# First prompt scores and spread queries between the halves of the second compression layers, and sampled values that wait for each copy where it is read

## The chip, the cores and the metric

The kernel runs on one NeuronCore of a Trainium2 chip. The metric is the device time of one execution in microseconds (us), and lower is better. The engines are TensorE (PE, with its weight loads as PEld), VectorE (DVE), ScalarE (ACT), GpSimd (POOL) and SyncE (SP). Each runs its own instructions in order and waits for the others on semaphores.

## The reference

Two layers of a decoder trunk for a prompt of 512 tokens and eight sampled sequences of four tokens each, all in 32-bit floats. In every layer a recurrent group (RG-LRU) and a sparse attention group read one projection of the normed input, their outputs are concatenated and projected, and a gated feed-forward with a short convolution follows. What matters here is the attention, which has three branches:

```
kc = _compress(cmp_rows[:, :, 0], cmpk_pe, cmpk_w1, cmpk_b1, cmpk_w2)      # keys, likewise the values vc
    # gelu(chunks @ w1 + b1) @ w2: two layers over chunks of 32 rows with stride 16
s = einsum(q_c, kc) * scale; p_cmp = softmax(s); o_cmp = p_cmp @ vc        # compressed branch
idx = top_k(blocks of 64 rows, by the sum of p_cmp over the query group, 16)
o_slc = softmax(q_r @ gathered keys) @ gathered values                     # selected branch
o_win = softmax(q_r @ last 512 keys) @ their values                        # window branch
o = gates[0] * o_cmp + gates[1] * o_slc + gates[2] * o_win
```

The prompt's tokens attend to the prompt. Each sampled sequence attends to its own past of 2048 rows, which lie in paged caches, and to its own new rows.

## The kernel before

The tokens of both groups (512 + 32 = 544) are kept transposed, 128 features on the partitions. A layer runs: input projection, recurrence, compression of the eight caches and of the prompt, attention, output projection, feed-forward. Every engine's program is written out by hand, and the order of the attention's work is a list `plan` (lines 343 to 383) that TensorE, VectorE and ScalarE each walk through, taking the parts that are theirs.

**Compression** (`compress`, line 512). There are nine units, the prompt's (`cmpp`) second to last and the last sampled sequence's last. For each unit TensorE makes a product for the keys (v = 0) and one for the values (v = 1), lines 525 to 541. VectorE combines them (L1918 to L1920), ScalarE applies the GELU (L1476), and TensorE multiplies by the second layer's weights (`compress2`, line 558), again one half for the keys and one for the values; `second_layer` on VectorE (line 2106) copies the two results away (L2119 and L2122; for the prompt L2125 and L2129, after a replicated copy of the hidden layer, L2110). The second layer of a unit stands on TensorE behind the next unit's first product. At the last unit the first scores of the prompt (`prompt_scores(l, 0)`, 16 rows of the profile) follow, then the last unit's value product and its own second layer.

**Around the seam.** VectorE takes the maximum of the first scores (`p_max(0)`, L2143) and transposes the first window's keys (L2205). ScalarE makes their exponentials (`p_exp(0)`, L1594) behind the last GELU, and then the exponential of the second sampled group's compressed scores (L1611). The queries of the sampled tokens are spread over the partitions by 16 small matmuls into two banks, 32 columns of output rows each (before, at the start of `prompt_attention`); VectorE copies one bank (L2305) and ScalarE the other (L1646) to `qrep`, which the sampled scores read. `group` of `sample_cmp` (line 664 on TensorE, 2071 on VectorE) sums the compressed probabilities over a query group and selects the blocks (L2080 to L2096).

**PSUM.** Outputs go to eight banks in fixed circles: `take(key, "quad")` hands out banks 0 to 3 in turn, `"two"` an aligned pair of them, `"three"` banks 4, 5 and 7. A bank is given only after its last reader is done, which is a semaphore wait of TensorE ahead of the first matmul.

**Sampled attention.** There are six units per layer: for each of two groups of four sequences the window, and two pairs of sequences for the selected rows (`sample_units`, line 337). Each goes through the parts keys, scores, turn, values. In `values` TensorE reads transposed probabilities that were copied in three pieces: `copy_first` on VectorE (L2193, the first eight steps of 128 rows), ScalarE (L1632, the other eight) and VectorE again (L2252, the new rows of the sequences themselves). Between its two copies VectorE transposes the next unit's keys (L2205). A window unit has four steps and no ScalarE copy.

Of the kernel before, what the change touches and what calls it, by code (L numbers as in the profile page):

```python
# [152 lines left out]
def hybrid_step(nc, I, O, known=None):  # L153
    ctx = ExitStack()
    with ctx:
# [188 lines left out]
        for n in range(-1, NU + 3):  # L344
# [9 lines left out]
            if n == 0:  # L354
                plan.append(("sample_cmp", "group", 1))
# [9 lines left out]
            for k, (G, e) in enumerate(sample_units):  # L365
                for part, at in SAMPLE_PARTS.items():
                    if n == BASE[k] + at and n >= 0 and (part != "output" or e == 2):
                        plan.append(("sample", part, (k, G, e)))
            for i in range(4):
                if n == first_unit[i] + 3:  # L370
                    plan.append(("tile", "values", i))
# [15 lines left out]
        def _(pe):  # L387
# [124 lines left out]
            def compress(l, us):  # L512
# [31 lines left out]
                for x, u in enumerate(us):  # L544
                    product(u, 0)
                    if x:
                        compress2(us[x - 1])
                    if u == us[-1]:
                        pe.wait_ge(sem("kT_copied"), after("kT_copied", (l, "w")))
                        pe.wait_ge(sem("q_roped"), after("q_roped", (l, 3)))  # L550
                        prompt_scores(l, 0)
                    product(u, 1)
                    if u == us[-1]:
                        compress2(u)
# [3 lines left out]
            def compress2(u):  # L558
                nch = NCH if u[1] == "cmp" else NCP
                for v in range(2):  # L560
                    b = take((u, "c2", v), "quad")
                    pe.wait_ge(sem("hidden_rep" if u[1] == "cmpp" and v else "hidden"), after("hidden_rep" if u[1] == "cmpp" and v else "hidden", (u, v)))
                    for h in range(2):
                        if v == 0:
                            m = nch - 1 if u[1] == "cmp" else nch
                            i = mm(pst[h * HD:(h + 1) * HD, b, 0:m], w2[:, 0, :], hid_of(u, 0)[:, h, :], True, True)
                        elif u[1] == "cmp":
                            i = mm(pst[0:nch - 1, b, h * HD:(h + 1) * HD], hid_of(u, 1)[:, h, :], w2[:, 1, :], True, True)
                        else:
                            i = mm(pst[:, b, h * HD:(h + 1) * HD], hidrep[:, h, :], w2[:, 1, :], True, True)  # L570
                    i.then_inc(sem("compressed2"), up("compressed2", (u, v)))
# [11 lines left out]
            def prompt_attention(l):  # L583
# [52 lines left out]

                b = take((l, "qrep"), "two")
                pe.wait_ge(sem("qbd_built"), after("qbd_built", l))
                for c in range(4):
                    for a in range(4):  # L640
                        o = pst[32 * a:32 * a + 32, b + c // 2, c % 2 * 256:c % 2 * 256 + 256]
                        j = mm(o, ident[:, 32 * c:32 * c + 32], qbd[:, 1].rearrange("p b r -> p (b r)"), True, True)
                j.then_inc(sem("q_spread"), up("q_spread", l))
# [54 lines left out]
            def sample_part(l, part, k, G, e):  # L698
# [52 lines left out]
                elif part == "values":  # L751
                    b = take((u, "O"), "three")
                    pe.wait_ge(sem("copied_v"), after("copied_v", (u, "ptn")))
                    if e is not None:
                        pe.wait_ge(sem("copied_a"), after("copied_a", (u, "pt", 1)))
                    m = 32 * len(batches)
                    for s in range(steps):
                        for y, x in enumerate(batches):
                            mm(pst[32 * x:32 * x + 32, b, 0:P], probs[:, m * s + 32 * y:m * s + 32 * y + 32], kv[y][:, s, P:2 * P], s == 0, False)
                    for y, x in enumerate(batches):  # L760
# [1024 lines left out]
        def _(ve):  # L1785
# [137 lines left out]
            for l in range(DEPTH):  # L1923
# [358 lines left out]
                for x, u in enumerate(us):  # L2282
# [11 lines left out]
                    if x == len(us) - 1:  # L2294
# [247 lines left out]
```

## Time and profile before

| what | us |
|---|---|
| median of 3 runs (lowest, highest) | 2067.69 (2066.29, 2070.61) |
| the profiled execution, its own time | 2064.35 |
| its span, first to last instruction | 2062.3 |
| TensorE busy | 1957.1 |
| VectorE busy | 1116.0 |
| GpSimd busy | 578.9 |
| ScalarE busy | 483.5 |

The mean granted TensorE clock is 0.978 of full speed, with 1.00 standing for 2.4 GHz and 0.50 for 1.2 GHz. Times in the timelines are counted from the start of the span. In layer 0 the compression's last unit starts near 290 us and attention ends near 485 us; in layer 1 both lie some 1007 us later. A matmul of 32-bit floats shows as two rows in the counts of the timeline. "idle before" is what an engine stood still ahead of a row, and behind the arrow stands what released it.

### The profile page before, as it was taken

How to read it: one execution, taken by the hardware profiler on the slowest of the kernel's cores; microseconds unless marked ns; L12 is line 12 of the kernel's file. 1: busy time of each engine (PE TensorE's matmuls, PEld its weight loads, DVE VectorE, ACT ScalarE, POOL GpSimd, SP SyncE). 2: the span in 40 equal slices, each digit the busy share in tenths (PEclk: the TensorE clock that was granted, in tenths of full speed). 3: DMA queues.
4: the chain of work that ended last, by engine and by line, in shares of the span. 5: the costliest groups of instructions: out<-in, count | busy, mean ns of one | idle time of the engine just before them, and what ended most of it. 6: DMA issues, size and time to landing. Idle time of an engine off the chain costs nothing. (4 is left out here: it accounts for less than half of the span.)

```text
span 2062.3 us, 32227 instructions
## 1 busy us (share of the span) xinstructions
PE 1957.1 (95%) x12314; PEld 1610.5 (78%) x12314; DVE 1116.0 (54%) x2225; ACT 483.5 (23%) x1106; POOL 578.9 (28%) x722
## 2 busy tenths in 40 slices
PE   7999998888999999999999999798899999999997
PEld 5789985656888888888887899655588888888885
DVE  4466766762456356354446767588525454554524
ACT  3341123332211111012224211233322111111121
POOL 2001313443213233433300122144421322333322
PEclk9999997999999999999999999799999999999998
DMA  8504542421322222224521064433312322222211
GB/s 273 121 1 144 176 144 113 165 93 42 94 82 82 82 82 82 82 82 112 165 70 41 12 216 143 164 119 129 93 46 69 91 82 82 82 82 82 82 31 49
DMA packets 246647, 205.33 MB, mean 100 GB/s; under 512 B 26808, under 2 KB 232352, under 8 KB 244064
## 3 DMA queue, kind: packets, MB, share of 16 engines
q1 hardware_dynamic: 231680, 126.13, 21.2%
q0 software_dynamic: 14816, 77.15, 10.3%
q8 instruction: 99, 1.62, 0.3%
q14 instruction: 52, 0.43, 0.1%
HBM read 197.09 MB, written 14.48 MB: 103 GB/s over the span
## 5 line engine op out<-in xcount | busy, mean ns | idle before, releaser
L921 PE MATMUL ps<-ar,w 128*128 128x272 f32 x960 | 226.6, 393 | 0.0
L410 PE MATMUL ps<-hT,wr 128*128 128x272 f32 x896 | 212.7, 395 | 0.6 <-ACT ov L1539 0.6
L921 PEld LDWEIGHTS ps<-ar,w 128*128 128x128 f32 x960 | 182.6, 190 | 37.4
L410 PEld LDWEIGHTS ps<-hT,wr 128*128 128x128 f32 x896 | 171.4, 192 | 36.6 <-issue 1.4
L1709 ACT ACTIVATE ar<-ps 128x272 f32<-128x272 f32 x168 | 66.7, 397 | 541.3 <-PE ps L921 366.8
L410 PE MATMUL ps<-hT,ar 128*128 128x272 f32 x640 | 151.6, 393 | 0.8 <-ACT ov L1539 0.6
L410 PEld LDWEIGHTS ps<-hT,ar 128*128 128x128 f32 x640 | 121.4, 190 | 27.0 <-issue 2.4
L1324 POOL TENSOR_TENSOR ar<-ar 128x272 f32<-128x272 f32 x56 | 48.8, 872 | 308.4 <-ACT ar L1709 308.4
L1264 POOL TENSOR_SCALAR ov<-ov,sm 128x128 f32<-128x128 f32 (+3 forms) x92 | 94.8, 1043 | 126.5 <-DVE sm L2154 126.5
L410 PE MATMUL ps<-ov,wr 128*128 128x272 f32 x480 | 115.1, 393 | 0.0
L1819 DVE RECIPROCAL ps<-ps 128x272 f32<-128x272 f32 x16 | 29.9, 1866 | 142.1 <-ACT ps L1442 142.1
L410 PEld LDWEIGHTS ps<-ov,wr 128*128 128x128 f32 x480 | 90.7, 190 | 18.1
L951 PE MATMUL ps<-turned,w 128*128 128x272 f32 x384 | 93.7, 394 | 0.6 <-DVE turned L2426 0.5
L1224 POOL DMA_INDIRECT ar<-in_cache_cmp_kv,idi x64 | 63.5, 991 | 107.8 <-PE ps L532 74.8
L921 PE MATMUL ps<-hT,wr 128*128 128x272 f32 x352 | 87.9, 393 | 0.0
L1891 DVE STREAM_TRANSPOSE ar<-ar 128x2048 f32<-128x2048 f32 (+1 forms) x36 | 76.8, 2134 | 17.4 <-DMA ar<-in_cache_cmp_kv,idi 16.5
L951 PEld LDWEIGHTS ps<-turned,w 128*128 128x128 f32 x384 | 72.7, 190 | 17.0 <-DVE turned L2426 2.3
L2380 DVE TENSOR_TENSOR ov<-ps,ar 128x272 f32<-128x272 f32 x20 | 8.8, 442 | 135.2 <-PE ps L921 135.2
L1594 ACT ACTIVATE ov<-ps,sm 128x128 f32<-128x128 f32 (+3 forms) x92 | 45.9, 512 | 147.7 <-DVE sm L2143 147.7
L921 PE MATMUL ps<-hT,w 128*128 128x272 f32 x320 | 79.9, 393 | 0.0
L921 PEld LDWEIGHTS ps<-hT,wr 128*128 128x128 f32 x352 | 67.0, 190 | 13.7
L410 PE MATMUL ps<-ar,w 32*32 32x128 f32 (+1 forms) x896 | 72.0, 455 | 3.3 <-DVE ar L2205 3.0
(397 smaller groups left out, 3818.1 us busy)
## 6 DMA issues: line engine op xcount, KB each, us to landing
wr<-in_ffn_w_in SPq DMA_DIRECT2D x53, 512.0 KB, 3.8
ar<-in_ffn_w_in SPq DMA_DIRECT2D x43, 512.0 KB, 3.9
wr<-in_ffn_w_down SPq DMA_DIRECT2D x27, 512.0 KB, 3.7
ar<-in_ffn_w_down SPq DMA_DIRECT2D x21, 512.0 KB, 3.8
ar<-in_cache_win_kv POOLq DMA_DIRECT2D x4, 2048.0 KB, 8.2
out_s_win<-in_cache_win_kv SPq DMA_DIRECT2D x16, 508.0 KB, 7.9
wr<-in_w_in SPq DMA_DIRECT2D x14, 512.0 KB, 3.4
ar<-in_w_in SPq DMA_DIRECT2D x12, 512.0 KB, 3.5
```

What stands on the lines that cost most here:

```text
L410: mm = lambda o, a, b, st, sp: nc.tensor.matmul(o, a, b, start=st, stop=sp)
L921: j = nc.tensor.matmul(pst[:, b + i, 0:TH], w[:, k, :], rhs(k), start=first and k == 0, stop=k == 3, skip_group_check=True)
L951: m = nc.tensor.matmul(pst[:, b + i, 0:TH], w[:, k, :], rhs(k), start=first and k == 0, stop=k == 3, skip_group_check=True)
L1224: po.indirect_dma_start(av(n)[:, c * 1024:(c + 1) * 1024], None, src, bass.IndirectOffsetOnAxis(ap=ixc, axis=0)).then_inc(sem(name), up(na ...
L1264: nc.gpsimd.tensor_scalar(pv, pv, sm[:, col:col + 1], None, ALU.mult).then_inc(sem("p_weighed"), up("p_weighed", (l, n, h)))
L1324: p(nc.gpsimd.tensor_tensor(r7, r7, r5, ALU.add))
L1594: act(p_slot(m)[:, x * L:(x + 1) * L], pst[:, b + h, x * L:(x + 1) * L], ACT.Exp, scale=-1.0, bias=sm[:, mc:mc + 1], accum_out=sm[:, col:c ...
L1709: act(part_of(x, f, i), pst[:, pair_bank(x, f) + bi, 0:TH], ACT.Copy).then_inc(sem("part_copied"), up("part_copied", (l, x, f, which)))
L1819: v(V.reciprocal(pst[:, b, 0:TH], pst[:, b, 0:TH]))
L1891: V.transpose(x[:, vv], x[:, vv]).then_inc(sem("chunks_turned"), up("chunks_turned", (u, vv)))
L2380: tt(gb[:, 2:2 + TH], pst[:, b + 2, 0:TH], u2, ALU.add).then_inc(sem("vector_step"), up("vector_step", frees=[("psum", (l, "g", f, 2))]))
```

## The change

Three things move, and no work is added or removed.

- At the last compression unit the first prompt scores stand between the two halves of the prompt unit's second layer, where they stood behind both. `compress2` takes the half as an argument.
- The spread queries stand between the two halves of the last unit's second layer, in banks 4 and 5, where they stood behind the second group's compressed scores in banks 2 and 3. VectorE's copy of them moves with them, ahead of the maximum of those scores. In the plan the second group's sum moves behind the first window's scores.
- In `values` the three waits stand where each copy is read: the first ahead of the first step, ScalarE's ahead of step 8, the new rows' ahead of the last matmuls.

```diff
-            if n == 0:
-                plan.append(("sample_cmp", "group", 1))
             if n == 1:
                 plan.append(("sample_cmp", "turn", 1))
...
                     if n == BASE[k] + at and n >= 0 and (part != "output" or e == 2):
                         plan.append(("sample", part, (k, G, e)))
+            if n == 0:
+                plan.append(("sample_cmp", "group", 1))
...
                 for x, u in enumerate(us):
                     product(u, 0)
-                    if x:
-                        compress2(us[x - 1])
                     if u == us[-1]:
+                        compress2(us[x - 1], 0)
                         pe.wait_ge(sem("kT_copied"), after("kT_copied", (l, "w")))
                         pe.wait_ge(sem("q_roped"), after("q_roped", (l, 3)))
                         prompt_scores(l, 0)
+                        compress2(us[x - 1], 1)
+                    elif x:
+                        compress2(us[x - 1], 0)
+                        compress2(us[x - 1], 1)
                     product(u, 1)
                     if u == us[-1]:
-                        compress2(u)
+                        compress2(u, 0)
+                        spread_queries(l)
+                        compress2(u, 1)
                     if x in CMP_PARTS:
                         sample_cmp(l, *CMP_PARTS[x])
...
+            def spread_queries(l):
+                S.bank_of[l, "qrep"] = 4
+                claim((l, "qrep"), (4, 5))
+                pe.wait_ge(sem("qbd_built"), after("qbd_built", l))
+                for c in range(4):
+                    for a in range(4):
+                        o = pst[32 * a:32 * a + 32, 4 + c // 2, c % 2 * 256:c % 2 * 256 + 256]
+                        j = mm(o, ident[:, 32 * c:32 * c + 32], qbd[:, 1].rearrange("p b r -> p (b r)"), True, True)
+                j.then_inc(sem("q_spread"), up("q_spread", l))
+                cyc["three"] = 2
...
-                b = take((l, "qrep"), "two")
-                pe.wait_ge(sem("qbd_built"), after("qbd_built", l))
...
                 elif part == "values":
                     b = take((u, "O"), "three")
-                    pe.wait_ge(sem("copied_v"), after("copied_v", (u, "ptn")))
-                    if e is not None:
-                        pe.wait_ge(sem("copied_a"), after("copied_a", (u, "pt", 1)))
+                    pe.wait_ge(sem("copied_v"), after("copied_v", (u, "pt", 0)))
                     m = 32 * len(batches)
                     for s in range(steps):
+                        if s == 8:
+                            pe.wait_ge(sem("copied_a"), after("copied_a", (u, "pt", 1)))
                         for y, x in enumerate(batches):
                             mm(pst[32 * x:32 * x + 32, b, 0:P], probs[:, m * s + 32 * y:m * s + 32 * y + 32], kv[y][:, s, P:2 * P], s == 0, False)
+                    pe.wait_ge(sem("copied_v"), after("copied_v", (u, "ptn")))
...
                         combine(u, 1, before(x))
                         second_layer(u)
+                        ve.wait_ge(sem("q_spread"), after("q_spread", l))
+                        cp(qrep[:, 0:2].rearrange("p c b r -> p (c b r)"), bank(psk((l, "qrep")))).then_inc(sem("qrep_copied_v"), up("qrep_copied_v", l, frees=[("psum", (l, "qrep"))]))
+                        ve.wait_ge(sem("qrep_copied_v"), now("qrep_copied_v"))
...
-                ve.wait_ge(sem("gates_spread"), after("gates_spread", l))
-                ve.wait_ge(sem("q_spread"), after("q_spread", l))
```

TensorE at the end of layer 0's compression, from the last unit's second layer on, with the semaphores that each row waits for. `hid,w` and `w,hid` are its two halves, `ov,cst` the spread queries, `turned,ov` the second group's compressed scores, `hT,ov` the first tile's, `hT,cst` the group sum, `ar,w` the first window's scores. Before:

```order
L410 MATMUL ps<-hid,w 64x127 [waits hidden,vector_step]
L410 MATMUL ps<-hid,w 64x127
L410 MATMUL ps<-w,hid 127x64 [waits hidden,vbd_built]
L410 MATMUL ps<-w,hid 127x64
L410 MATMUL ps<-turned,ov 32x127 [waits qbd_built,copied_v,odd_copied]
L410 MATMUL ps<-turned,ov 32x127 [waits qbd_built,copied_v] x3
L410 MATMUL ps<-ov,cst 32x256 [waits p_exp,qbd_built,vbd_built]
L410 MATMUL ps<-ov,cst 32x256 x15
L410 MATMUL ps<-hT,ov 128x32 [waits copied_v]
L410 MATMUL ps<-hT,ov 128x32 x7
L410 MATMUL ps<-hT,cst 128x127 [waits pn_ready,odd_copied]
L410 MATMUL ps<-ar,w 32x128 [waits qrep_copied_v,qrep_copied_a,keys_turned]
```

With the change:

```order
L410 MATMUL ps<-hid,w 64x127 [waits hidden,copied_v]
L410 MATMUL ps<-hid,w 64x127
L410 MATMUL ps<-ov,cst 32x256 [waits qbd_built,odd_copied]
L410 MATMUL ps<-ov,cst 32x256 x15
L410 MATMUL ps<-w,hid 127x64 [waits hidden,p_exp]
L410 MATMUL ps<-w,hid 127x64
L410 MATMUL ps<-turned,ov 32x127 [waits qbd_built,copied_v,combined]
L410 MATMUL ps<-turned,ov 32x127 [waits qbd_built,copied_v] x3
L410 MATMUL ps<-hT,ov 128x32 [waits copied_v,vbd_built]
L410 MATMUL ps<-hT,ov 128x32 x7
L410 MATMUL ps<-ar,w 32x128 [waits qrep_copied_a,qrep_copied_v,keys_turned,p_exp,copied_v]
L410 MATMUL ps<-ar,w 32x128 x31
```

The queries have moved from behind the compressed scores to between the halves, and their wait for `p_exp`, the first softmax, now stands at the second half; the window scores come ahead of the group sum.

VectorE at the same place: the copies of the two halves, the maximum of the second group's scores (`TENSOR_REDUCE sm<-ps`), the copy of the spread queries (`w<-ps`), the first tile's compressed scores, and the group. Before:

```order
L2119 COPY turned<-ps 128x127 [waits compressed2,combined]
L2122 COPY turned<-ps 127x128 [waits compressed2,copied_v]
L2076 TENSOR_REDUCE sm<-ps 128x1 [waits scored,copied_v]
L2305 COPY w<-ps 128x512 [waits q_spread,gates_spread,neg_max]
L2165 TENSOR_TENSOR hT<-ps,cst 128x256 [waits scored,qrep_copied_v]
L2168 TENSOR_REDUCE sm<-hT 128x8 [waits vector_step]
L2169 TENSOR_SCALAR sm<-sm 128x8 [waits vector_step]
L2170 TENSOR_TENSOR hT<-hT,sm 128x256 [waits vector_step]
L2080 TENSOR_SCALAR sm<-sm 128x1 [waits p_exp,cmp_shifted]
L2081 RECIPROCAL sm<-sm 128x1 [waits vector_step]
L2082 TENSOR_SCALAR hT<-hT,sm 128x127 [waits vector_step]
L2086 COPY hT<-ps 128x127 [waits group_summed,pn_ready]
```

With the change:

```order
L2127 COPY turned<-ps 128x127 [waits compressed2,combined]
L2130 COPY turned<-ps 127x128 [waits compressed2,copied_v]
L2309 COPY w<-ps 128x512 [waits q_spread,copied_v]
L2084 TENSOR_REDUCE sm<-ps 128x1 [waits scored,qrep_copied_v]
L2173 TENSOR_TENSOR hT<-ps,cst 128x256 [waits scored,neg_max]
L2176 TENSOR_REDUCE sm<-hT 128x8 [waits vector_step]
L2177 TENSOR_SCALAR sm<-sm 128x8 [waits vector_step]
L2178 TENSOR_TENSOR hT<-hT,sm 128x256 [waits vector_step]
L2228 COPY turned<-ps 128x4x32 [waits scored,cmp_shifted]
L2228 COPY turned<-ps 128x4x32
L2088 TENSOR_SCALAR sm<-sm 128x1 [waits p_exp,vector_step]
L2089 RECIPROCAL sm<-sm 128x1 [waits vector_step]
```

The copy of the queries is one row earlier and waits for the second half's copy and no longer for the maximum, and the two copies of the window's scores (L2228) have come in ahead of the group.

TensorE at the values of the first pair of sequences in layer 0: the transposes of a prompt unit, the values of the 16 steps (`ar,turned`), those of the new rows (`ov,turned`), and the next pair's scores. Before:

```order
L593 MATMUL ps<-cst,ov 128x128 [waits p_weighed,copied_a]
L593 MATMUL ps<-cst,ov 128x128 x3
L410 MATMUL ps<-ar,turned 32x128 [waits copied_a,copied_v]
L410 MATMUL ps<-ar,turned 32x128 x31
L410 MATMUL ps<-ov,turned 32x128 x2
L410 MATMUL ps<-wr,w 32x512 [waits keys_turned,p_exp]
```

With the change:

```order
L608 MATMUL ps<-cst,ov 128x128 [waits p_weighed,copied_a]
L608 MATMUL ps<-cst,ov 128x128 x3
L410 MATMUL ps<-ar,turned 32x128 [waits copied_v]
L410 MATMUL ps<-ar,turned 32x128 x15
L410 MATMUL ps<-ar,turned 32x128 [waits copied_a]
L410 MATMUL ps<-ar,turned 32x128 x15
L410 MATMUL ps<-ov,turned 32x128 [waits copied_v]
L410 MATMUL ps<-ov,turned 32x128
L410 MATMUL ps<-wr,w 32x512 [waits keys_turned,p_exp]
```

One stop for two copies, ahead of everything, has become three stops: ahead of the first 16 matmuls, ahead of the next 16, and ahead of the last two.

## Rows read from the trace of the kernel before

**Rows 1.** The page, part 1: busy time, share and instructions of each engine.
```profile
PE 1957.1 (95%) x12314; PEld 1610.5 (78%) x12314; DVE 1116.0 (54%) x2225; ACT 483.5 (23%) x1106; POOL 578.9 (28%) x722
```

**Rows 2.** Waits of PE: who waited for whom, us in total, times, longest.
```profile
PE ps L410 <- ACT ov L1594: 12.1, 4, 3.3
...
PE ps L410 <- DVE turned L2252: 9.4, 6, 3.2
```

**Rows 3.** Timeline of PE, layer 0: start, us, operation [idle before <-releaser].
```profile
298.27 0.63 PE L410 MATMUL ps<-w,hT 128*128 128x64 f32 x4 [1.63 <-DVE hT L2110]
298.83 1.16 PE L410 MATMUL ps<-ov 64*128 64x128 f32 x16
...
305.48 0.44 PE L410 MATMUL ps<-hid,w 128*64 128x127 f32 x4
...
311.64 3.35 PE L410 MATMUL ps<-ov,cst 128*32 128x256 f32 x32 [3.34 <-ACT ov L1594]
...
318.52 0.77 PE L410 MATMUL ps<-hT,cst 128*128 128x127 f32 x2 [2.52 <-DVE hT L2082]
319.21 1.96 PE L410 MATMUL ps<-ar,w 32*32 32x128 f32 x64
```

**Rows 4.** Timeline of ACT, layer 0, same stretch.
```profile
306.67 0.51 ACT L1476 ACTIVATE hid<-hid,sm 128x254 f32<-128x254 f32 x1 [4.30 <-DVE hid L1920]
...
311.42 0.37 ACT L1611 ACTIVATE hT<-ps,sm 128x127 f32<-128x127 f32 x1
```

**Rows 5.** Timeline of DVE, layer 0, same stretch.
```profile
302.49 2.31 DVE L2205 STREAM_TRANSPOSE ar<-ar 128x2048 f32<-128x2048 f32 x1
305.64 0.29 DVE L1918 TENSOR_TENSOR hid<-ps,hT 128x128 f32<-128x128 f32 x1 [0.84 <-PE ps L532]
...
308.06 0.29 DVE L2122 COPY turned<-ps 127x128 f32<-127x128 f32 x1 [1.15 <-PE ps L410]
...
315.15 0.69 DVE L2305 COPY w<-ps 128x512 f32<-128x512 f32 x1 [6.42 <-PE ps L410]
316.12 0.42 DVE L2165 TENSOR_TENSOR hT<-ps,cst 128x256 f32<-128x256 f32 x1 [0.28 <-PE ps L410]
...
317.70 0.15 DVE L2080 TENSOR_SCALAR sm<-sm 128x1 f32<-128x1 f32 x1
...
321.81 0.49 DVE L2220 COPY turned<-ps 128x128 f32<-128x128 f32 x2
323.34 0.30 DVE L2143 CUSTOM_DVE_ANT_0 ps<-ps,wr 128x128 f32<-128x128 f32 x1 [1.04 <-PE ps L410]
```

**Rows 6.** Timeline of PE, layer 1, the last compression unit.
```profile
1307.87 3.65 PE L525 MATMUL ps<-ar,w 128*128 128x128 f32 x16
1311.36 1.95 PE L528 MATMUL ps<-ar,w 128*128 128x128 f32 x16
```

**Rows 7.** Windows: length, busy us (count) of each engine, PEclk, DMA, GB/s.
```profile
312.00:314.00 2.00, 2.00 (x24) 1.13 (x20) 0.00 (x0) 0.00 (x0) 0.00 (x0) 0.50 1.02 434
318.00:338.00 20.00, 16.05 (x206) 12.96 (x208) 14.47 (x64) 6.86 (x29) 9.74 (x16) 0.50 0.01 4
434.50:437.20 2.70, 2.66 (x26) 2.69 (x28) 2.53 (x9) 1.24 (x3) 0.83 (x1) 0.50 0.02 6
```

**Rows 8.** Timeline of PE, layer 0: sampled values of two pairs, and what follows.
```profile
368.73 3.69 PE L410 MATMUL ps<-ar,turned 128*32 128x128 f32 x64 [1.18 <-DVE turned L2252]
...
434.54 0.39 PE L410 MATMUL ps<-ar,turned 128*32 128x128 f32 x1 [3.23 <-DVE turned L2252]
...
439.56 0.63 PE L410 MATMUL ps<-ar,w 32*32 32x512 f32 x4
```

**Rows 9.** Timeline of DVE, layer 0, beside the second of these pairs.
```profile
429.53 4.66 DVE L2205 STREAM_TRANSPOSE ar<-ar 128x2048 f32<-128x2048 f32 x2
434.22 0.21 DVE L2252 COPY turned<-ps 32x64 f32<-32x64 f32 x1
...
443.41 0.69 DVE L2227 CUSTOM_DVE_ANT_1 w<-ps,hid 64x512 f32<-64x512 f32 x1 [2.99 <-PE ps L410]
```

More of the change, by code:

```diff
@@ L551, in compress, with compress2 @@
                         prompt_scores(l, 0)
+                        compress2(us[x - 1], 1)
+                    elif x:
+                        compress2(us[x - 1], 0)
+                        compress2(us[x - 1], 1)
                     product(u, 1)
                     if u == us[-1]:
-                        compress2(u)
+                        compress2(u, 0)
+                        spread_queries(l)
+                        compress2(u, 1)
                     if x in CMP_PARTS:
                         sample_cmp(l, *CMP_PARTS[x])
-            def compress2(u):
+            def compress2(u, v):
@@ L559, in compress2 @@
                 nch = NCH if u[1] == "cmp" else NCP
[L560 to L571, printed above, removed]
+                b = take((u, "c2", v), "quad")
@@ new lines, in compress2 @@
+                pe.wait_ge(sem("hidden_rep" if u[1] == "cmpp" and v else "hidden"), after("hidden_rep" if u[1] == "cmpp" and v else "hidden", (u, v)))
+                for h in range(2):
+                    if v == 0:
+                        m = nch - 1 if u[1] == "cmp" else nch
+                        i = mm(pst[h * HD:(h + 1) * HD, b, 0:m], w2[:, 0, :], hid_of(u, 0)[:, h, :], True, True)
+                    elif u[1] == "cmp":
+                        i = mm(pst[0:nch - 1, b, h * HD:(h + 1) * HD], hid_of(u, 1)[:, h, :], w2[:, 1, :], True, True)
+                    else:
+                        i = mm(pst[:, b, h * HD:(h + 1) * HD], hidrep[:, h, :], w2[:, 1, :], True, True)
@@ new lines, in compress2 @@
+                i.then_inc(sem("compressed2"), up("compressed2", (u, v)))
+            def spread_queries(l):
[8 more added lines that the diff above has]
+                cyc["three"] = 2
@@ L635, in cmp_values @@
                     j.then_inc(sem("summed_values"), up("summed_values", (l, i, "c"), frees=[("ts", n)]))
-                b = take((l, "qrep"), "two")
-                pe.wait_ge(sem("qbd_built"), after("qbd_built", l))
[L639 to L643, printed above, removed]
                 for who_, what, n in plan:
@@ L2299, in _ @@
                         second_layer(u)
+                        ve.wait_ge(sem("q_spread"), after("q_spread", l))
+                        cp(qrep[:, 0:2].rearrange("p c b r -> p (c b r)"), bank(psk((l, "qrep")))).then_inc(sem("qrep_copied_v"), up("qrep_copied_v", l, frees=[("psum", (l, "qrep"))]))
+                        ve.wait_ge(sem("qrep_copied_v"), now("qrep_copied_v"))
                     if x in CMP_PARTS:
                         sample_cmp(*CMP_PARTS[x])
-                ve.wait_ge(sem("gates_spread"), after("gates_spread", l))
-                ve.wait_ge(sem("q_spread"), after("q_spread", l))
-                cp(qrep[:, 0:2].rearrange("p c b r -> p (c b r)"), bank(psk((l, "qrep")))).then_inc(sem("qrep_copied_v"), up("qrep_copied_v", l, frees=[("psum", (l, "qrep"))]))
-                ve.wait_ge(sem("qrep_copied_v"), now("qrep_copied_v"))
                 for who_, what, n in plan:
```

## The prediction

> **What bounds the kernel now.** The page comes first: TensorE is busy for 1957.1 us, 95% of the span [rows 1]. Work that the change leaves as it is therefore costs the same, and time can only come out of TensorE's idle time and out of stretches in which its clock is at the lower level. So the waits of TensorE come next. Two of them belong to code that the change touches: 12.1 us behind ScalarE's exponentials, and 9.4 us behind VectorE's copy of the turned new keys, six times [rows 2]. The timelines then give the place of each, and the windows the clock.
>
> The first place is the end of the compression, once per layer. TensorE waits 1.63 us ahead of the second half of the prompt unit's second layer, 3.34 us ahead of the spread queries, and 2.52 us ahead of the group sum [rows 3]. VectorE meanwhile stands idle for 6.42 us until the queries are spread, and only then takes up the compressed scores, the group and the first tile's next maximum [rows 5]. The second place is the sampled values: TensorE waits 1.18 us and 3.23 us for a copy that VectorE issues behind two transpositions of 4.66 us together [rows 8, 9]. Six waits sum to 9.4 us, so each layer has these two and, if the layers are alike, a third one of 9.4/2 - 1.18 - 3.23 = 0.29 us.
>
> **The change part by part.** No instruction is added or removed, no DMA moves, and the queues of GpSimd and SyncE read as before. Only TensorE's and VectorE's orders and TensorE's waits differ. Times below are layer 0's.
>
> *The first scores between the halves.* They take 1.16 us and now run inside the wait of 1.63 us. The second half starts where it did, at 298.27, or later, for it now takes the bank of the first half and must wait until VectorE has emptied it. VectorE's copies of 127 columns take 0.29 us [rows 5] and this one has 32 columns, so between 0 and 0.29 later; I take 0.2. TensorE is then 0.9 us ahead, but VectorE is not: its transposition, which everything after that half pushes 0.2 later, ends at 302.49 + 2.31 + 0.2 = 305.0, and its next step, which began at 305.64 because it waited for TensorE [rows 5], can start at 305.05. The gain up to here is 0.6 us.
>
> *The spread queries.* They leave the place behind the softmax. Their cost of 3.35 us was paid at clock 0.50 [rows 3, 7]; now they stand in TensorE's wait from about 305.0 on, where even 3.35 us are hidden. But the wait for the softmax doesn't vanish. Before, the second half took bank 1 and the queries waited for banks 2 and 3, which hold the first scores; now the second half takes bank 2 and waits for the softmax itself. ScalarE's last GELU started at 306.67 [rows 4] and the softmax behind it released TensorE at 311.64 [rows 3], 4.97 later. With the GELU 0.6 earlier, the second half starts at 311.04, where it started right after the GELU before.
>
> *What hangs on it.* The second half and the compressed scores come from 311.04 on. VectorE copies the value half (0.29, row at 308.06) when it has run 0.63, so until about 312.1, then the queries (0.69) until 312.8, then takes the maximum (as long as that copy, 0.3) until 313.1 [rows 5]. ScalarE's exponential of the second group, at 311.42 before [rows 4], now follows at 313.15 and with its sum read takes about 0.55 (estimate from 0.37 and a read); its copy of the queries, priced like VectorE's at 0.69, ends at 314.4. So the window scores start at 314.5, against 319.21. They took 1.96 at clock 0.50 [rows 3, 7]; at the full level I bound them by half, 0.98. VectorE has done the shift of the compressed scores (316.12 to 317.70, 1.58 long [rows 5]) beside that. Then its two copies (0.49), the three steps from 317.70 until the group sum at 318.52 (0.82), and from the group sum to the end of the selection at 321.81, 3.29 us. With 0.15 for the handover from TensorE to VectorE (305.48 to 305.64 [rows 3, 5]), the next maximum, at 323.34 before, starts at 314.5 + 0.98 or 1.96 + 0.15 + 0.49 + 0.82 + 3.29 = 320.2 or 321.2. That is a gain of 3.1 or 2.1, the 0.6 included; I take 2.6. The scores that it reads now stand behind the group sum on TensorE and need 1.2 to 2 us, less than the 3.29 beside them, so they aren't late. From there the tiles run on VectorE and ScalarE, and the lead is kept.
>
> *Layer 1* has the same waits, and one thing more: its last value product took 3.65 us for 16 rows where the next 16 took 1.95 [rows 6]. That is 1.70 us of half clock right after the wait of 1.63 that the scores now fill. VectorE's step behind it waited for TensorE here too, so nearly all of it is gained: I take 1.6. Layer 1 gains 2.6 + 1.6 = 4.2 if this goes, and 2.8 if it stays. I take 4.2.
>
> *The values.* Their first half now waits for VectorE's first copy, done before the transpositions start at 429.53 [rows 9]; the second half for ScalarE's, which no wait of TensorE names; the last rows for the late copy. Of the six waits 1.18, 0.29 and 3.23 go in each layer. At the longest, TensorE was free at 434.54 - 3.23 = 431.31; at the full level the 64 rows take 3.69 us [rows 8], so they end at 435.0, behind the late copy's end at 434.43 [rows 9], and nothing new waits. Before, they ended at 439.56, 5.02 us after their start, since the clock was 0.50 from 434.5 to 437.2 [rows 7]. That is 3.2 us without the clock and 4.5 with it; I take 4.3. VectorE can use it: it stood idle for 2.99 us ahead of the next scores [rows 9], and its step just ahead of that was itself waiting for these values. For the first wait I take 1.0, since the scores behind it need a bank whose softmax ends only shortly before. Together 1.0 + 0.29 + 4.3 = 5.6 per layer, 11.2 in all.
>
> *Sum:* 2.6 + 4.2 + 11.2 = 18.0 us off the profiled execution's own 2064.35 us, so 2046.4. That execution lies 3.3 us under the median of the runs, 2067.69; on the scale of the median the forecast is **2049.7 us**.
>
> *A rule against the change.* TensorE now idles in one piece from 307 or 308 (the end of the queries, at half of 3.35 us or the whole) to 311.04. Before, after the 3.34 us, the row shows clock 0.50 [rows 3, 7] under the queries alone, and the low stretch begins only behind the next wait, at 318. The Trainium skill, page "TensorE: Matmul & The Clock Gate", section "Why this matters for your kernels", says that a long idle gap between bursts of matmuls brings the array back to half rate. By that rule the window scores run at half rate and the first place gives the 2.1 of the two values; by the row, where the clock came back after the first burst, it gives 3.1.
>
> **The rivals.**
> 1. *The softmax only moves.* The second half waits for it now, and with it the copies, the maximum and the exponential. If these steps follow each other more slowly than summed, the first place gives nothing: 2067.7 - 11.2 = 2056.5. For it: the exponential moves 1.7 us later. Against it: VectorE's idle 6.42.
> 2. *The values only move.* What comes next is VectorE's in any case, so only the waits go, without the clock, and half of these 1.0 + 0.29 + 3.1 = 4.4 per layer is given back, which leaves 4.4 for both layers. Then 2067.7 - 6.8 - 4.4 = 2056.5 too, with the first place whole. Against it: the idle 2.99.
> 3. *Slower, by the clock.* The low stretch from 318 to 338 [rows 7] grows. At 0.50 the window scores' kind of work takes up to twice as long, so each us of it costs up to half a us where TensorE is the bound. To eat 18.0 us and add 4.1 it would have to last some 44 us longer, 22 in each layer, to about 360 in layer 0: 2071.8. The point from which it decides is the idle piece of 4 us: if the clock isn't back until the tiles are half done. Against it: that stretch follows on idle time now, and less is left of it.
> 4. *No change:* the new start of the values and of the chain are both eaten by VectorE, whose queue is as long as before. 2067.7 to 2064.
>
> **How the numbers follow.** Forecast 0.6; rivals 1 and 2 together 0.28; rival 4 0.07; rival 3 0.05. About 0.2% (4.1 us) is what a measurement of this kernel can tell from no change. Lower end: 3.1 + 4.8 in the first place, 1.2 + 0.3 + 4.5 twice in the second, 19.9; a low stretch shorter by a few us gives 1 to 2 more, and the runs scatter by 4.3, so 2043. Upper end: the rivals' 2056.5 and 2 of scatter, so 2058.5. Faster 0.88, same 0.08, slower 0.04.
>
> **What would show it.** Right: no wait of TensorE for the late copy (L2252 before) over 0.3 us; a wait of about 4 us at the second half of the last unit, released by the exponentials; the queries spread ahead of it; the first tile's next maximum 2 to 3 us nearer to that unit's start. Wrong: the values pausing before their ninth step or their last rows; the lead at that maximum gone by the time the first pair's keys are scored; more low clock than before.

## The result, and the profile after

The changed kernel takes 2061.28 us (median of 10 runs, 2055.89 to 2063.97) where the kernel before took 2066.99 us (10 runs beside it): a ratio of 0.9967, 95% interval 0.9952 to 0.9981. That is a gain of some 7 us with an interval of 4 to 10, where 18.0 was forecast, and 2.8 us above the upper end of the range. The profiled execution took 2057.82 us with a span of 2055.8 us.

The waits of TensorE first, in the order of [rows 2] (who waited for whom: us in total, times, longest):

```profile
PE ps L410 <- ACT ov L1602: 14.4, 4, 4.1
...
PE ps L410 <- DVE turned L2260: 5.3, 5, 1.6
...
PE ps L410 <- DVE wr L2213: 3.4, 2, 1.7
```

L1602 and L2260 are the lines 1594 and 2252 of before. The wait for the late copy of the new rows was to go down to nothing, and it is still there, five times. Its sum is smaller than the 9.4 of before, but most of what is missing stands in the third of these lines, the wait for VectorE's key transposes, which was 0.2 us before. The timeline of TensorE in layer 0, from the prompt unit's second layer on, answers to [rows 3]:

```profile
296.02 0.31 PE L410 MATMUL ps<-hid,w 128*64 128x32 f32 x4
296.26 1.16 PE L410 MATMUL ps<-ov 64*128 64x128 f32 x16
298.10 0.66 PE L410 MATMUL ps<-w,hT 128*128 128x64 f32 x4 [0.68 <-DVE hT L2133]
...
304.47 1.93 PE L410 MATMUL ps<-ov,cst 128*32 128x256 f32 x32
310.51 0.66 PE L410 MATMUL ps<-w,hid 128*127 128x64 f32 x4 [4.11 <-ACT ov L1602]
...
314.04 1.96 PE L410 MATMUL ps<-ar,w 32*32 32x128 f32 x64 [0.63 <-ACT w L1654]
317.50 0.77 PE L410 MATMUL ps<-hT,cst 128*128 128x127 f32 x2 [1.51 <-DVE hT L2090]
```

The first scores (1.16) stand in the wait that was 1.63 and is 0.68 now, the queries in the idle time behind the last unit's first half, and the softmax's wait has moved to the second half, 4.11 long. The window's scores come at 314.04 instead of 319.21. In layer 1 the row of 3.65 us at half clock ([rows 6]) is at full speed:

```profile
1305.98 2.01 PE L525 MATMUL ps<-ar,w 128*128 128x128 f32 x16
```

VectorE's next maximum, at 323.34 before [rows 5], shows what came out of it:

```profile
320.79 0.30 DVE L2151 CUSTOM_DVE_ANT_0 ps<-ps,wr 128x128 f32<-128x128 f32 x1
...
1328.33 0.30 DVE L2151 CUSTOM_DVE_ANT_0 ps<-ps,wr 128x128 f32<-128x128 f32 x1
```

The first half that opens this stretch ran at 296.33 before and at 296.02 here, so layer 0 gained 323.34 - 320.79 - 0.31 = 2.24 us. In layer 1 it ran at 1304.28 and 1303.41, and the same maximum at 1333.24 before: 4.91 - 0.87 = 4.04 us.

Then the first pair's values, on TensorE, and VectorE beside them ([rows 8, 9] for the like of before):

```profile
362.90 3.69 PE L410 MATMUL ps<-ar,turned 128*32 128x128 f32 x64 [1.14 <-DVE turned L2260]
```

```profile
357.22 0.69 DVE L2201 COPY turned<-ps 128x512 f32<-128x512 f32 x1
357.94 2.31 DVE L2213 STREAM_TRANSPOSE wr<-wr 128x2048 f32<-128x2048 f32 x1
360.29 2.31 DVE L2213 STREAM_TRANSPOSE ar<-ar 128x2048 f32<-128x2048 f32 x1
362.63 0.21 DVE L2260 COPY turned<-ps 32x64 f32<-32x64 f32 x1
```

The first copy, the only one that the first half is meant to wait for, was done at 357.91. TensorE was free at 361.76. It started at 362.90, when the last of these rows was done (362.84), at the very first product, as before the change. At the first pair of the other group, the one whose wait was 3.23, the same happens in two steps:

```profile
407.76 0.58 PE L410 MATMUL ps<-ar,w 32*32 32x512 f32 x1 [1.72 <-DVE wr L2213]
...
433.06 0.42 PE L410 MATMUL ps<-ar,turned 128*32 128x128 f32 x1 [1.16 <-DVE turned L2260]
```

The pair's scores wait 1.72 us for the key transposes (0.17 before), and its values 1.16 us for the late copy.

The clock, in windows as in [rows 7], the first line from the kernel before and the others from the change:

```profile
345.00:350.00 5.00, 5.00 (x40) 2.88 (x34) 4.32 (x14) 2.28 (x9) 4.63 (x5) 0.53 0.00 0
...
311.50:314.00 2.50, 1.91 (x20) 1.77 (x16) 1.48 (x5) 1.05 (x3) 0.00 (x0) 0.50 1.01 433
...
318.00:338.00 20.00, 16.19 (x153) 12.74 (x152) 16.11 (x62) 6.70 (x28) 9.75 (x16) 0.50 0.00 1
345.00:352.00 7.00, 7.00 (x74) 3.58 (x70) 5.16 (x21) 2.53 (x9) 4.96 (x6) 1.00 0.56 197
410.50:417.00 6.50, 6.50 (x38) 3.08 (x33) 3.02 (x11) 0.64 (x2) 2.50 (x3) 0.50 0.48 156
427.50:437.00 9.50, 8.34 (x57) 5.83 (x59) 9.09 (x16) 2.81 (x7) 2.07 (x2) 0.50 0.01 2
```

In the change the stretch from 311.5 to 338 is at half clock, right behind the idle 4.11 us, and so are two more stretches of layer 0, at 410.5 and at 427.5. Near 345 it is the kernel before that ran at half clock. The stretch from that opening first half to the start of the output projection (the first products out of `ov,ar` with 272 columns) took 485.27 - 296.33 = 188.94 us in layer 0 before and 484.61 - 296.02 = 188.59 here; in layer 1, 1492.06 - 1304.28 = 187.78 and 1485.50 - 1303.41 = 182.09. In this one execution the lead of layer 0 is spent by the end of the layer, and layer 1 keeps all of its own. On the way layer 0's lead was larger, counted from the opening first half: 5.5 us at the first pair's values (362.90 against 368.73), where the kernel before had lost time near 345; 4.3 at the scores at 407.76 (412.35 before); and 1.2 at the values at 433.06 (434.54 before).

### The profile page after: what moved, and what is told of

Read it like the earlier page. It is cut to its first block and busy times, and to the rows that moved or that the text cites. A ratio compares the mean times of both kernels' runs of the same rounds, so it can differ in the third digit from the quotient of the medians.

```text
span 2055.8 us, 32225 instructions
## 1 busy us (share of the span) xinstructions
PE 1959.6 (95%) x12314; PEld 1609.5 (78%) x12314; DVE 1116.2 (54%) x2225; ACT 483.9 (24%) x1106; POOL 579.8 (28%) x722
## 5 line engine op out<-in xcount | busy, mean ns | idle before, releaser
L1899 DVE STREAM_TRANSPOSE ar<-ar 128x2048 f32<-128x2048 f32 (+1 forms) x36 | 76.8, 2134 | 16.3 <-DMA ar<-in_cache_cmp_kv,idi 15.5
L1602 ACT ACTIVATE ov<-ps,sm 128x128 f32<-128x128 f32 (+3 forms) x92 | 45.9, 513 | 146.3 <-DVE sm L2151 146.3
```

The source lines that it names most:

```text
L1602: act(p_slot(m)[:, x * L:(x + 1) * L], pst[:, b + h, x * L:(x + 1) * L], ACT.Exp, scale=-1.0, bias=sm[:, mc:mc + 1], accum_out=sm[:, col:c ...
L1899: V.transpose(x[:, vv], x[:, vv]).then_inc(sem("chunks_turned"), up("chunks_turned", (u, vv)))
```

## The experiments

The question was why the values did not gain. The theory was that the bank of their accumulator holds them. `take((u, "O"), "three")` hands out banks 4, 5 and 7 in a circle. Between a pair's new rows ("ptn") and its accumulator ("O") TensorE takes two banks, for the prompt's turned probabilities; so in all four pairs of a layer the accumulator gets the very bank that the new rows were turned into (pair 0 of group 0: rows in 4, 5, 7, then 4 and 5, then 7). The bank is free when VectorE has copied the new rows, and `take` waits for that on `copied_v`, the semaphore on which the added stop waits too, only for a later value. In the order's rows one name stands for both.

Ten kernels ran, each in 5 rounds against the kernel before, in three batches in which the kernel before had medians of 2067.68, 2065.22 and 2067.83 us; so it is the ratios that compare them. "Both mends" are ScalarE's early copy and the next bank together. The two last columns are the stretch from that first half to the output projection in the profiled execution, in us; before, they are 188.94 and 187.78.

| kernel | median us (runs) | ratio to before, 95% | mean clock | layer 0 | layer 1 |
|---|---|---|---|---|---|
| the change | 2061.28 (10) | 0.9967 (0.9952 to 0.9981) | 0.9762 | 188.59 | 182.09 |
| front only | 2057.73 (12) | 0.9954 (0.9937 to 0.9971) | 0.9769 | 184.22 | 185.21 |
| values only | 2063.18 (12) | 0.9982 (0.9967 to 0.9996) | 0.9760 | 186.23 | 187.87 |
| new rows by ScalarE | 2052.01 (6) | 0.9907 (0.9881 to 0.9934) | 0.9768 | 177.16 | 182.52 |
| next bank for the half | 2051.64 (6) | 0.9921 (0.9899 to 0.9944) | 0.9792 | 181.38 | 181.37 |
| by ScalarE, one stop | 2047.64 (6) | 0.9903 (0.9875 to 0.9930) | 0.9770 | 183.89 | 179.19 |
| both mends | 2044.45 (5) | 0.9892 (0.9863 to 0.9922) | 0.9774 | 179.65 | 181.38 |
| by ScalarE, no front | 2057.20 (12) | 0.9959 (0.9940 to 0.9979) | 0.9759 | 185.60 | 182.98 |
| between the keys | 2049.44 (6) | 0.9921 (0.9890 to 0.9951) | 0.9775 | 178.45 | 182.26 |
| queries first | 2050.27 (6) | 0.9906 (0.9889 to 0.9923) | 0.9768 | 181.03 | 181.01 |
| all on VectorE | 2052.51 (6) | 0.9923 (0.9908 to 0.9938) | 0.9763 | 182.42 | 176.38 |

**Front only.** The change with the values' waits as they were.

```diff
-                    pe.wait_ge(sem("copied_v"), after("copied_v", (u, "pt", 0)))
+                    pe.wait_ge(sem("copied_v"), after("copied_v", (u, "ptn")))
+                    if e is not None:
+                        pe.wait_ge(sem("copied_a"), after("copied_a", (u, "pt", 1)))
...
```

> The change with the front alone: the values wait for VectorE's second copy in one stop, as before the change. My theory: the split wait of the values brings nothing, because their accumulator takes the PSUM bank out of which that second copy reads the turned new rows, so the time is that of the whole change, 0.997 of before (about 2061 us), with the same waits of 1.1 to 3.2 us at the first product of the values. Rival, the prediction as it stood: the values bring 11.2 of the 18 us; then this kernel is slower than the change by what the values brought, and at most 0.5 us faster than before if the front brought nothing.

It is as fast as the whole change (0.9954 beside 0.9967, the intervals overlap). The values' split waits brought nothing that shows here.

**Values only.** The kernel before, with the change's three separate waits and nothing else.

```diff
-                    pe.wait_ge(sem("copied_v"), after("copied_v", (u, "ptn")))
-                    if e is not None:
-                        pe.wait_ge(sem("copied_a"), after("copied_a", (u, "pt", 1)))
+                    pe.wait_ge(sem("copied_v"), after("copied_v", (u, "pt", 0)))
...
+                    pe.wait_ge(sem("copied_v"), after("copied_v", (u, "ptn")))
```

> The kernel before with the values' waits alone: first half behind VectorE's first copy, second half behind its second. My theory (the bank is shared, the stop only moves from the wait in front of the values to the wait for their bank): within 0.2% of before, about 2067 us, and the waits on PE ahead of the values stay at some 9 us in all. Rival (the split works, and the front ate its gain): 11 us faster than before, 0.9945.

0.9982, 3.7 us with an interval of 0.8 to 6.8: far from 11. The waits for the late copy are what they were:

```profile
PE ps L410 <- DVE turned L2253: 9.1, 6, 3.2
```

The 3.7 is not in these waits, and the kernel with the front alone, beside the change, gives the other sign (2.7 us lost). What the values' part of the change is worth lies near zero and can't be told more closely than some 4 us either way.

**New rows by ScalarE.** The pairs' new rows are copied by ScalarE, right behind its copy of the second half of the probabilities, and no longer by VectorE behind the transpositions. The values' last rows wait for ScalarE.

```diff
-                    pe.wait_ge(sem("copied_v"), after("copied_v", (u, "ptn")))
+                    new = "copied_v" if e is None else "copied_a"
+                    pe.wait_ge(sem(new), after(new, (u, "ptn")))
...
+                        ac.wait_ge(sem("turned"), after("turned", (u, "ptn")))
+                        act(probs_new[0:NS, 0:64], pst[0:NS, psk((u, "ptn")), 0:64], ACT.Copy).then_inc(sem("copied_a"), up("copied_a", (u, "ptn"), frees=[("psum", (u, "ptn"))]))
...
-                    elif part in ("turn", "turn1"):
-                        if e is None:
-                            copy_first(k, u)
+                    elif part == "turn":
+                        copy_first(k, u)
```

> The whole change, and the pairs' turned new rows copied by ScalarE right behind its own copy of the probabilities, so that the bank which the values' accumulator takes is read out early, while VectorE still turns its rows. My theory: the first half of the values then starts without a wait in the pairs' steps, and the kernel gains what the prediction gave the values, 8 to 11 us: 0.991 to 0.993 of before, about 2051 us. Rival (what follows the values is late anyway: the keys' copies by VectorE or the clock hand it back): the same as the change, 0.997, with the waits moved behind the values.

0.9907: another 12 us off the change (2067 x (0.9967 - 0.9907)). The timelines of ScalarE and of TensorE at the first pair:

```profile
359.78 0.60 ACT L1641 ACTIVATE turned<-ps 128x512 f32<-128x512 f32 x1 [0.59 <-PE ps L756]
360.41 0.21 ACT L1644 ACTIVATE turned<-ps 32x64 f32<-32x64 f32 x1
```

```profile
361.16 1.09 PE L608 MATMUL ps<-cst,ov 128*128 128x128 f32 x8
362.18 3.69 PE L410 MATMUL ps<-ar,turned 128*32 128x128 f32 x64
```

The copy costs ScalarE 0.21 us and is done at 360.62. The values follow the products before them without a gap, and no row of TensorE in either layer waits for the new rows any more. The values that before took 5.02 us behind the wait of 3.23, partly at half clock, run here from 424.33 on at a clock of 1.00 and take 3.6.

**The same, with one stop.** All waits ahead of the first product again.

```diff
+                    pe.wait_ge(sem("copied_v"), after("copied_v", (u, "pt", 0) if e is not None else (u, "ptn")))
+                    if e is not None:
+                        pe.wait_ge(sem("copied_a"), after("copied_a", (u, "ptn")))
...
```

> The whole change with ScalarE's copy of the pairs' new rows, but all waits of the values in one stop ahead of their first product. My theory: once the bank is read out early, where the wait stands brings next to nothing, since VectorE's first copy and both of ScalarE's are done within 2 us of each other: within 0.15% of the kernel that has ScalarE's copy and the split waits (0.991 of before, about 2052 us). Rival (the split hides ScalarE's second copy): 1 to 1.5 us per pair on PE ahead of the values come back in the eight pair steps, 4 to 8 us more than that kernel, 0.993 to 0.995.

0.9903, beside 0.9907 with three stops. Where the wait stands, the thing that the change moved, makes no difference that shows once the copy is early, and it made none while the copy was late. The intervals here are some 5 us to either side, so a difference of a few us would not be seen.

**Between the keys.** VectorE keeps the copy, but for the first pair of a group makes it between its two transpositions.

```diff
                             V.transpose(x, x).then_inc(sem("keys_turned"), up("keys_turned", n))
                             ve.wait_ge(sem("keys_turned"), now("keys_turned"))
+                            if e == 2 and n == load_no[l, "slc", 4 * G + e]:
+                                copy_new((l, "pair", G, 0))
...
```

> The whole change, with VectorE's copy of the new rows of each first pair of a group moved from behind its two key transposes (2.31 us each) to between them; the second pair of each group is left as it was, and ScalarE copies nothing more. If the bank is what holds the values, the waits of 1.1 to 1.6 us in the first pairs (two per layer) go, and the time falls by 3 to 6 us from the change, 0.994 to 0.995 of before. Rival (it was ScalarE's copy that helped, by something other than the bank): as the change, 0.997.

0.9921, 9.5 us off the change, more than the 3 to 6 expected, though the interval (0.9890 to 0.9951) reaches the expected 0.994 to 0.995. VectorE's timeline, and the longest wait for the copy that is left on TensorE:

```profile
359.51 2.31 DVE L2219 STREAM_TRANSPOSE wr<-wr 128x2048 f32<-128x2048 f32 x1
361.86 0.21 DVE L2199 COPY turned<-ps 32x64 f32<-32x64 f32 x1
362.11 2.31 DVE L2219 STREAM_TRANSPOSE ar<-ar 128x2048 f32<-128x2048 f32 x1
...
426.74 0.30 PE L410 MATMUL ps<-ar,turned 128*32 128x128 f32 x1 [0.83 <-DVE turned L2199]
```

The copy is done at 362.07, and the first pair's first product starts at 363.26 with no wait. Of the waits for the copy 1.1 us is left in two rows: this one, at the other group's first pair, where the copy still stands behind one transposition of 2.31 us, and 0.25 at a second pair. So it is the time of the copy that counts, not the engine. That the second pairs were left alone cost little: their late copy stands behind one transposition or none.

**By ScalarE, without the front.** The kernel before with both diffs, the split waits of the values alone and ScalarE's copy:

```diff
...
+                        act(probs_new[0:NS, 0:64], pst[0:NS, psk((u, "ptn")), 0:64], ACT.Copy).then_inc(sem("copied_a"), up("copied_a", (u, "ptn"), frees=[("psum", (u, "ptn"))]))
...
```

> The kernel before with the split waits of the values and ScalarE's copy of the pairs' new rows, without the front of the change. My theory: the gain of ScalarE's copy is independent of the front, so 7 to 11 us under before, 0.9945 to 0.9965, and the waits of 9.4 us at the first product of the values are gone. Rival (in the kernel before the keys' copies or the prompt's products hold PE next): within 0.15% of before, with the same idle time at other products.

0.9959: 8.5 us off before, and 4.8 off the values alone, where the two intervals overlap. The waits for the copy are gone without the front too.

**The next bank for the second half.** The last unit's second half waits 4.11 us since its bank is emptied by the exponentials; two extra steps of the circle give it another one, and three more leave what follows as it was.

```diff
                         spread_queries(l)
+                        cyc["quad"] += 2
                         compress2(u, 1)
+                        cyc["quad"] += 3
```

> The whole change, and the second half of the last prompt's second compression layer takes the next bank instead of that which ScalarE's exponentials free, so that the 4.11 us wait at its first product goes in both layers. My theory: the window's scores come about 2.3 us earlier in each layer, 4 to 5 us less than the change, about 0.9945 of before (2056 us), unless the half clock in which the stretch stands takes it. Rival (the chain there is bound by VectorE's softmax statistics, which start no earlier): the same as the change within 0.1%.

0.9921, better than the 0.9945 expected, but not for the reason given alone. The wait did not go, it moved to the window's scores; the last of these rows waits 3.09 us in the change too:

```profile
307.54 0.62 PE L410 MATMUL ps<-w,hid 128*127 128x64 f32 x4
...
312.99 1.96 PE L410 MATMUL ps<-ar,w 32*32 32x128 f32 x64 [3.24 <-ACT w L1656]
...
324.98 2.08 PE L410 MATMUL ps<-ov 64*128 64x256 f32 x8 [3.09 <-ACT ov L1604]
```

From the queries (305.62) to the last of these rows it is 19.36 us; with the change it was 326.04 - 304.47 = 21.57. So 2.2 us are there in this layer, as expected, and 2.35 in layer 1, some 4.5 of a difference of 9.5. The rest goes with the clock: the mean of its six runs is 0.9792, against 0.9762 of the change. That this edit brings the higher clock is not shown: the three later kernels that hold it ran at 0.9763 to 0.9774.

**Both mends.** The diff of ScalarE's copy of the new rows and that of the next bank together:

```diff
+                        ac.wait_ge(sem("turned"), after("turned", (u, "ptn")))
...
+                        cyc["quad"] += 2
                         compress2(u, 1)
```

> The whole change with both mends: ScalarE copies the pairs' new rows, and the second half of the last prompt's second compression layer takes the next bank. If the two act on different waits, their gains add: 9 from the first and 7 to 9 from the second, about 2043 to 2046 us, 0.988 to 0.990 of before. Rival (one of the two was the clock's doing and not the wait's): no better than either alone, about 2051 us, 0.992.

0.9892: the lowest of all, but its interval holds 0.9907 too. That the two gains add is not shown.

**Queries first.** Both mends, and ScalarE's copy of the spread queries ahead of its exponentials, as the window's scores waited for it.

```diff
+                        ac.wait_ge(sem("q_spread"), after("q_spread", l))
+                        b = psk((l, "qrep"))
+                        act(qrep[:, 2:4].rearrange("p c b r -> p (c b r)"), bank(b + 1), ACT.Copy).then_inc(sem("qrep_copied_a"), up("qrep_copied_a", l, frees=[("psum", (l, "qrep"))]))
                         p_exp(0)
```

> Both mends, and ScalarE's copy of the spread queries (0.60 us) put ahead of its eight exponentials of the last prompt. With the next bank for the second half the window's scores waited 3.24 us per layer for that copy, which stood behind the exponentials at 312.13. My theory: the wait goes, the window's scores start at about 309.7, and the kernel gains up to 3 us per layer over both mends, 0.986 to 0.988 of before, if what follows (VectorE's statistics of the scores) moves with it. Rival (the stretch is bound by the exponentials and the statistics behind them, and the stop only moves again): within 0.1% of both mends, 0.989.

0.9906, not faster than both mends (0.9892), so nearer to the rival than to the theory, though its interval is too wide to hold the rival to 0.1%. The same row now waits for the exponentials instead; ScalarE's rows are the first and the last of that chain:

```profile
318.57 1.96 PE L410 MATMUL ps<-ar,w 32*32 32x128 f32 x64 [2.88 <-ACT ov L1605]
...
314.27 1.28 ACT L1605 ACT_TABLE_LOAD   x1
...
318.23 0.24 ACT L1605 ACTIVATION_READ_ACCUMULATOR ov<-ps,sm 128x1 f32 x1
```

The stop has stood at the queries, at the second half, at ScalarE's copy and at the window's scores in turn. What ends last in this place is ScalarE's eight exponentials behind a table load of 1.28 us, and none of the four orders tried goes round them.

**All on VectorE.** The copy between the keys, the next bank, and the queries first, each by its diff above:

```diff
+                                copy_new((l, "pair", G, 0))
...
+                        cyc["quad"] += 2
```

> The whole change with VectorE's copy of the new rows between the key transposes, the next bank for the second half, and ScalarE's copy of the queries ahead of the exponentials; ScalarE copies no new rows. My theory: 3 to 6 us from the first, and what the other two brought in the kernel with both mends: 0.987 to 0.990 of before, a little behind the kernel in which ScalarE copies the new rows, since the second pair of each group still waits. Rival (ScalarE's copy delays its exponentials, so that VectorE's place is the better): equal or faster than that kernel.

0.9923, a little outside what was expected, and as fast as the copy between the keys by itself. With the row above it: what the next bank and the early queries add to an early copy isn't measurable here.

## Why the prediction missed

**The front held.** The first scores hide the wait as said: the second half starts 0.14 us later against its opening half (298.10 - 296.02 against 298.27 - 296.33), where 0.2 was taken. The softmax holds the second half until 310.51, 4.78 behind the GELU where 4.97 was taken. Layer 0 gained 2.24 where the sum had 2.6 between 2.1 and 3.1; layer 1 gained 4.04 where it had 4.2. So 6.3 for 6.8, up to VectorE's maximum. The 1.6 of layer 1 that came from the clock was no accident of one execution: the row that took 3.65 us there takes 3.67 and 3.68 in the two other kernels without the front, and 2.00 or 2.01 in all nine with it. At the end of the layers the front alone has 4.7 and 2.6, 7.3 in all (188.94 - 184.22 and 187.78 - 185.21), and over its twelve runs 9.5 with an interval of 6 to 13. Rival 1, that the softmax only moves, is out.

**The rule on idle gaps.** The idle time ahead of the second half ended at 310.51, and from 311.5 on the clock is 0.50, with the window's scores at 1.96 us under it, so the layer gained the lower of the two sums. The Trainium skill, page "TensorE: Matmul & The Clock Gate", section "Why this matters for your kernels", had it so: after a long idle gap between bursts the array falls back to half rate. The trace agrees (4.11 us idle, then 0.50), and the 2.6 that lay in between was 0.4 too much.

**The values are the step that failed.** The prediction says: "Their first half now waits for VectorE's first copy, done before the transpositions start", and takes 11.2 us from it, of the 18.0. The line of the change says so, but the line above it, `take`, waits for the late copy all the same. Measured were 2.7 us lost (the change against the front alone) and 3.7 gained (the values alone, 0.8 to 6.8), so nothing near the 11.2. The wait for the copy stayed at the first product, at 362.90 with 1.14, and 9.1 us in all, up to 3.2 at a time, in the kernel with the values alone and in that with the next bank, which holds the change's split too. In the profile of before there was a hint that I passed over: the releaser named there is the late copy, and that was read as the stop written in `values`, without asking which bank the accumulator gets. Rival 2, which keeps 4.4 us for the values, and rival 4 don't describe it either: nothing was given back behind the values, since their start stayed behind the late copy.

**The size of the term was about right.** With the copy early, the waits vanish (ScalarE) or fall to 1.1 us (VectorE), and 12.4 or 9.5 us come off the change; without the front it is 8.5 off before, of which 4.8 come off the values alone. 11.2 lies among these, each of which has an interval of several us. What the forecast described is about what the change and an early copy do together: 19.2 and 16.3 us off before, where 18.0 was forecast.

That the place of the stop decides nothing of the size forecast is shown by two pairs of kernels: with the late copy one stop or three, and with the early copy one stop or three, give the same within their intervals. That it is the bank follows from the row at 362.90: only two waits stand ahead of that product, the first copy's, done 5 us earlier, and that in `take`. The late copy with another bank for the accumulator was not tried. In the circle of three banks, by the program, whichever product takes the new rows' bank next would wait in its place; a bank from outside the circle stays untested. The Trainium skill, page "Perfetto Trace Analysis", section "Matmuls", advises to rotate independent groups of matmuls through different banks so that emptying one overlaps the next; here the rotation comes back after two takes, and the emptying stands behind 4.62 us of transpositions, so it overlaps no longer.

**Open:** why the profiled execution of the change lost layer 0's lead (188.59) when the kernel with the front alone kept 4.7 us of it. The half clock from 410.5 to 417 stands where TensorE lost it, but what brought that stretch into this execution no run here tells.

## What to carry to other kernels

When a wait is split so that a product can start on the part that is ready, list everything that the first product waits for, the place it writes to included: a buffer out of a circle is free only when the reader of its last tenant is done, and that reader may be the very step one wanted not to wait for. In a listing of waits by semaphore two values of one semaphore look like one. If a stop has moved once without the time moving, look for the work that ends last (here a small copy behind long transpositions, and the exponentials) and move that: 0.21 us of copying, made earlier, took 9.5 to 12.4 us off, where the whole change had taken some 7.

## What was not expected of the hardware

The granted clock differs from run to run of one kernel, and the time with it. The kernel before ran 51 times beside the experiments: 2061.92 to 2079.33 us, at mean clocks of 0.978 to 0.971. A straight line through these runs gives 1.9 us for each 0.001 of mean clock. By that line, kernels of the table that differ by 0.001 to 0.003 in mean clock would differ by 2 to 6 us along with it, and at this size (18 us were forecast, some 7 came) a single profiled execution doesn't tell the worth of an edit: layer 0's stretch was 0.35 us shorter than before in the change's and 11.8 us in that of ScalarE's copy, layer 1's 5.7 and 5.3.

The same short wait went with a drop of the clock in one place and not in another. Before the change TensorE waits 1.63 us in both layers ahead of the prompt unit's second half. In layer 0 the last unit's first 16 rows then take 2.06 us, in layer 1 3.65, and so it is in all three kernels without the front. Why the two layers differ no run here tells.
